# Two transformer blocks on one core: gathers issued from a loop, with other loop bounds on VectorE and TensorE

### What is the reference?

```python
def peer_ffn(x, w_query, sub_keys, expert_u, expert_v):
    ...
        s_top, i_top = lax.top_k(sc, PEER_TOPK)
        cand = s_top[:, :, 0, :, None] + s_top[:, :, 1, None, :]
        cand_idx = i_top[:, :, 0, :, None] * PEER_NKEYS + i_top[:, :, 1, None, :]
        ...
        best, pos = lax.top_k(cand, PEER_TOPK)
        eidx = jnp.take_along_axis(cand_idx, pos, axis=-1)
        g = jax.nn.softmax(best, axis=-1)
        u = jnp.take(expert_u, eidx, axis=0)
        h = jax.nn.gelu(jnp.einsum('thkd,td->thk', u, xb))
        vv = jnp.take(expert_v, eidx, axis=0)
        return jnp.einsum('thk,thkd->td', (g * h.astype(jnp.float32)).astype(xb.dtype), vv)
```

### What was edited?

GpSimd's 16 heads become: head 0 written out, a loop of 7 trips with two heads each (1 to 14), and head 15 written out. A loop needs fixed addresses, so the table of indices for all 16 heads becomes two tables of one head, used in turn, by GpSimd and by VectorE's `select`. Each gather in the loop waits on a value computed from the trip count, and a `sem_inc` on a new semaphore, on which nothing waits, stands ahead of it. VectorE's loop goes over heads 8 to 13 in 3 trips, and `first_tile_out`, which adds and hands out tile 0, comes after the loop and not after head 8. TensorE's `add_rows` can take a part of a head: heads 6 and 7 of tile 0 become a loop of 3 trips with 8 rows each and 8 rows written out, and tile 1 becomes 8 rows written out, a loop of 14 trips of 8 rows, and 8 rows written out.

```diff
--- before.py
+++ after.py
@@ -195,7 +195,7 @@
         cand = at("cand", T + 512, [P, TOPK * TOPK])
         cand_rest = at("cand_rest", T + 768, [P, TOPK * TOPK])
         hit = at("hit", T + 1024, [P, TOPK, TOPK])
-        expert = at("expert", T + 1280, [P, TB * PEER_HEADS, TOPK], u32)
+        expert = [at(f"expert{i}", T + 1280 + TOPK * i, [P, TOPK], u32) for i in range(2)]
         diag = [at(f"diag{i}", T + 1536 + 128 * i, [P, P]) for i in range(4)]
         tk_top = sb("tk_top", [P, 2, TOPK])
         tk_ix = sb("tk_ix", [P, 2, TOPK], u32)
@@ -256,7 +256,7 @@
         half_added = sem("half_added")
         soft_ready, gelu_done, wgt_done, diag_ready = sem("soft_ready"), sem("gelu_done"), sem("wgt_done"), sem("diag_ready")
         out_ready, stored = sem("out_ready"), sem("stored")
-        dve_held = sem("dve_held")
+        dve_held, pool_held = sem("dve_held"), sem("pool_held")
         dve_step, pool_step = sem("dve_step"), sem("pool_step")
 
         class Steps:
@@ -459,25 +459,38 @@
             query_remainders(0, range(4))
 
             LAST = TB * PEER_HEADS - 1
-            for n in range(TB * PEER_HEADS):
-                pool.wait_ge(expert_ready, n + 1)
-                for k in range(TOPK):
-                    pool.wait_ge(row_free, n * TOPK + k + 1)
-                    if n == 0 and k == 0:
-                        pool.wait_ge(g_filled[1], C_OUT2 + 1)
-                    if n == 0 and k == 6:
-                        pool.wait_ge(g_filled[1], FILLED_FIRST)
-                    if n == 0 and k == 7:
-                        pool.wait_ge(squared, ALL_SQUARES)
-                    whole = n < LAST or k < APART
-                    nc.gpsimd.indirect_dma_start(
-                        out=uv_ring[k % RING][:, 0:(2 * D if whole else D)], out_offset=None, in_=peer_uv,
-                        in_offset=bass.IndirectOffsetOnAxis(ap=expert[:, n, k:k + 1], axis=0),
-                    ).then_inc(row_landed[k % RING], 16)
+
+            def gather(k, par, width=2 * D):
+                nc.gpsimd.indirect_dma_start(
+                    out=uv_ring[k % RING][:, 0:width], out_offset=None, in_=peer_uv,
+                    in_offset=bass.IndirectOffsetOnAxis(ap=expert[par][:, k:k + 1], axis=0),
+                ).then_inc(row_landed[k % RING], 16)
+
+            pool.wait_ge(expert_ready, 1)
+            for k in range(TOPK):
+                pool.wait_ge(row_free, k + 1)
+                if k == 0:
+                    pool.wait_ge(g_filled[1], C_OUT2 + 1)
+                if k == 6:
+                    pool.wait_ge(g_filled[1], FILLED_FIRST)
+                if k == 7:
+                    pool.wait_ge(squared, ALL_SQUARES)
+                gather(k, 0)
+            with pool.Fori(0, PEER_HEADS - 1) as i:
+                for j in range(2):
+                    pool.wait_ge(expert_ready, i * 2 + (j + 2))
+                    for k in range(TOPK):
+                        pool.wait_ge(row_free, i * (2 * TOPK) + ((j + 1) * TOPK + k + 1))
+                        pool.sem_inc(pool_held, 1)
+                        gather(k, 1 - j)
+            pool.wait_ge(expert_ready, LAST + 1)
+            for k in range(TOPK):
+                pool.wait_ge(row_free, LAST * TOPK + k + 1)
+                gather(k, 1, 2 * D if k < APART else D)
             for k in range(APART, TOPK):
                 nc.gpsimd.indirect_dma_start(
                     out=uv_ring[k % RING][:, D:2 * D], out_offset=None, in_=peer_uv,
-                    element_offset=D, in_offset=bass.IndirectOffsetOnAxis(ap=expert[:, LAST, k:k + 1], axis=0),
+                    element_offset=D, in_offset=bass.IndirectOffsetOnAxis(ap=expert[1][:, k:k + 1], axis=0),
                 ).then_inc(v_landed[k - APART], 16)
 
 
@@ -1469,7 +1482,7 @@
                         me.link(V.tensor_tensor(hit[:], hit[:], tk_ixf[:, a, :].unsqueeze(1).to_broadcast([P, TOPK, TOPK]), ALU.mult))
                         me.link(V.tensor_reduce(picked[:, a, :], hit[:], axis=AX.X, op=ALU.add))
                     me.link(V.scalar_tensor_tensor(out=eidx_f[:], in0=picked[:, 0, :], scalar=float(NKEYS), in1=picked[:, 1, :], op0=ALU.mult, op1=ALU.add))
-                    V.tensor_copy(expert[:, ds(n, 1), :].rearrange("p a k -> p (a k)"), eidx_f[:]).then_inc(expert_ready, 1)
+                    V.tensor_copy(expert[par][:], eidx_f[:]).then_inc(expert_ready, 1)
 
             def dots(n, par, b, rows):
 
@@ -1533,17 +1546,15 @@
             remainders = {0: {4 + 2 * q: (1, q) for q in range(4)}, 1: {9 + 2 * q: (2, q) for q in range(4)}, 3: {9 + 2 * q: (3, q) for q in range(4)}}
             dve.wait_ge(lo_ready, 4 * (M_SECOND + 1))
             for n in range(PEER_HEADS):
+                steps = me.n
                 expert_head(n, n % 2, 0, scores=late_scores.get(n, ()), parts_at=(3, 5, 7, 9) if n == 1 else (1, 3, 5, 7), after=remainders.get(n, {}))
-            expert_head(8, 0, 1)
-            first_tile_out()
-            steps = me.n
-            expert_head(9, 1, 1)
             PER = me.n - steps
-            with dve.Fori(0, 2) as i:
+            with dve.Fori(0, 3) as i:
                 me.enter(i, 2 * PER)
                 for par in range(2):
-                    expert_head(i * 2 + (10 + par), par, 1)
-            me.leave(2, 2 * PER)
+                    expert_head(i * 2 + (PEER_HEADS + par), par, 1)
+            me.leave(3, 2 * PER)
+            first_tile_out()
             expert_head(14, 0, 1)
             expert_head(15, 1, 1, next_head=False)
             last_tile_out()
@@ -1979,10 +1990,10 @@
                 second_part(q, 1)
 
 
-            def add_rows(b, i, begin=False, end=False, after={}):
-
-                for k in range(TOPK):
-                    pe.wait_ge(diag_ready, i * TOPK + (b * ROWS + k + 1))
+            def add_rows(b, i, begin=False, end=False, after={}, first=0, rows=TOPK, at=0):
+
+                for k in range(first, first + rows):
+                    pe.wait_ge(diag_ready, i * rows + (b * ROWS + (k + 1 if rows == TOPK else at + k - first + 1)))
                     last_head = end and b == TB - 1
                     if last_head and k >= APART:
                         pe.wait_ge(v_landed[k - APART], 16)
@@ -2014,14 +2025,15 @@
             add_rows(0, 3, after={0: part(2, 2, 1), 3: part(2, 3, 1), 6: turned(2, 1), 8: scored(2, 1), 12: part(3, 0, 0), 14: part(3, 1, 0)})
             add_rows(0, 4, after={0: part(3, 2, 0), 2: part(3, 3, 0), 5: turned(3, 0), 7: scored(3, 0), 9: part(3, 0, 1), 12: part(3, 1, 1)})
             add_rows(0, 5, after={0: part(3, 2, 1), 3: part(3, 3, 1), 6: turned(3, 1), 8: scored(3, 1)})
-            add_rows(0, 6)
-            add_rows(0, PEER_HEADS - 1, end=True)
+            with pe.Fori(0, 3) as i:
+                add_rows(0, i, rows=RING, at=6 * TOPK)
+            add_rows(0, 0, end=True, first=RING, rows=RING, at=(PEER_HEADS - 1) * TOPK + RING)
             for b in range(TB):
                 pe.wait_ge(g_free[2 + b], FREED_SECOND[b] + 3)
-            add_rows(1, 0, begin=True)
-            with pe.Fori(0, PEER_HEADS - 2) as i:
-                add_rows(1, i + 1)
-            add_rows(1, PEER_HEADS - 1, end=True)
+            add_rows(1, 0, begin=True, rows=RING)
+            with pe.Fori(0, 2 * PEER_HEADS - 2) as i:
+                add_rows(1, i, rows=RING, at=RING)
+            add_rows(1, 0, end=True, first=RING, rows=RING, at=ROWS - RING)
 
 
 NAMES = ["x", "x_t", "gain_cols", "w_in", "att_sinks", "w_att_o", "w_ret_o", "w_out", "norm_ffn", "w_gate", "w_up", "w_down",
```

### What does the profiler show before the change?

How to read it: one execution, slowest core, us unless ns; L and a number is a source line. 1 busy time by engine, 2 the same in 40 slices (tenths; PEclk the granted TensorE clock), 3 DMA queues, 4 the chain that set the end, 5 groups by cost and what they waited for, 6 DMA issues and landing times.

```text
span 1193.7 us, 12629 instructions
## 1 busy us (share of the span) xinstructions
PE 1052.5 (88%) x3792; PEld 660.8 (55%) x3792; DVE 808.8 (68%) x1678; ACT 613.5 (51%) x1347; POOL 330.9 (28%) x287
## 2 busy tenths in 40 slices
PE   6999999999999999988989998878777776878777
PEld 5788878888878877875445444423222332333232
DVE  4763667765555588878587786766776677667754
ACT  6464554554545467735564655445444444543453
POOL 1000000100000000034355454554544445545441
PEclk9999999999999999999999999999999999999999
DMA  8453337955625754529999999999999999999996
GB/s 317 142 186 131 124 125 243 311 179 187 197 91 177 256 182 159 194 110 421 416 421 422 421 421 421 421 421 422 420 422 422 417 409 420 400 412 422 422 422 276
DMA packets 95684, 369.53 MB, mean 310 GB/s; under 512 B 6592, under 2 KB 30152, under 8 KB 62992
## 3 DMA queue, kind: packets, MB, share of 16 engines
q0 software_dynamic: 38464, 273.46, 55.5%
q1 hardware_dynamic: 57168, 95.44, 23.9%
HBM read 367.81 MB, written 1.06 MB: 309 GB/s over the span
## 4 chain that ended last, share of the span: by engine, by line
PE 51%; DMA 24%; DVE 16%; ACT 4%; issue 4%; POOL 1%; DVEq 0%; SPq 0%; ACTq 0%
DMA uv_ring<-in_peer_uv,expert 24%; PE gemm L1990 13%; PE gemm L1581 11%; PE gemm L1583 11%; PE gemm L1582 11%; DVE uv_ring L1479 5%; PE trb L1575 2%; DVE w_lo L938 1%; DVE hit L1467 1%; POOL uv_ring L473 1%; DVE hit L1469 1%; PE mmb L1661 1%; DVE picked L1470 1%; ACT w_hi L500 1%; ACT diag L896 1%
## 5 line engine op out<-in xcount | busy, mean ns | idle before, releaser
L1990 PE MATMUL gemm<-uv_ring,diag 128*128 128x512 f32 x1024 | 490.8, 621 | 115.7 <-ACT diag L896 113.7
L1479 DVE CUSTOM_DVE_ANT_0 uv_ring<-uv_ring,xn 128x1024 f32<-128x1024 f32 x256 | 309.9, 1222 | 150.7 <-DMA uv_ring<-in_peer_uv,expert 147.7
L1990 PEld LDWEIGHTS gemm<-uv_ring,diag 128*128 128x128 f32 x1024 | 188.7, 195 | 392.7 <-ACT diag L896 221.2
L473 POOL DMA_INDIRECT uv_ring<-in_peer_uv,expert x256 | 314.2, 1227 | 329.4 <-PE gemm L1990 306.3
L938 DVE TENSOR_TENSOR w_lo<-raw,w_hi 128x1024 fp32r<-128x1024 f32 (+1 forms) x184 | 193.2, 1061 | 149.3 <-ACT w_hi L500 148.8
L500 ACT ACTIVATE w_hi<-raw 128x1024 fp32r<-128x1024 f32 (+1 forms) x184 | 168.7, 927 | 181.1 <-PE gemm L1583 178.9
L1581 PE MATMUL gemm<-w_hi,hT_hi 128*128 128x512 f32 (+1 forms) x592 | 243.5, 411 | 13.2 <-DVE w_lo L938 12.8
L1583 PE MATMUL gemm<-w_hi,hT_lo 128*128 128x512 f32 (+1 forms) x592 | 228.6, 386 | 0.0
L1582 PE MATMUL gemm<-w_lo,hT_hi 128*128 128x512 f32 (+1 forms) x592 | 228.3, 386 | 0.0
L890 ACT ACTIVATE hid_g<-hid,scales 128x1 f32<-128x1 f32 x256 | 75.0, 293 | 296.5 <-DVE hid L1479 295.0
L1581 PEld LDWEIGHTS gemm<-w_hi,hT_hi 128*128 128x128 f32 x592 | 112.0, 189 | 42.3 <-DVE w_lo L938 14.2
(11 more groups left out here) (244 smaller groups left out, 860.1 us busy)
## 6 DMA issues: line engine op xcount, KB each, us to landing
raw<-in_w_in SPq DMA_DIRECT2D x31, 1024.0 KB, 5.1
raw<-in_w_gate SPq DMA_DIRECT2D x22, 512.0 KB, 4.0
raw<-in_w_up SPq DMA_DIRECT2D x22, 512.0 KB, 5.0
raw<-in_w_down SPq DMA_DIRECT2D x22, 512.0 KB, 3.3
raw<-in_w_out SPq DMA_DIRECT2D x8, 1024.0 KB, 5.2
raw<-in_peer_w_query SPq DMA_DIRECT2D x8, 1024.0 KB, 5.1
uv_ring<-in_peer_uv,expert POOLq DMA_INDIRECT x258, 12.7
raw<-in_w_ret_o SPq DMA_DIRECT2D x4, 1024.0 KB, 5.1
```

Source lines behind the costliest of these rows:

```text
L473: nc.gpsimd.indirect_dma_start(out=uv_ring[k % RING][:, 0:(2 * D if whole else D)], out_offset=None, in_=peer_uv, in_offset=bass.IndirectO ...
L1479: V.tensor_tensor_reduce(out=u_row, in0=u_row, in1=xn[:, b, :], scale=1.0, scalar=0.0, op0=ALU.mult, op1=ALU.add, accum_out=hid[par][:, k: ...
L1990: last = nc.tensor.matmul(gemm[2 * b + n][:], diag[k % 4][:], uv_ring[k % RING][:, D + n * CHUNK:D + (n + 1) * CHUNK], start=(begin and k ...
```

### How long did it take before?

| what | value |
|---|---|
| time, median of 3 runs | 1195.79 us (1195.31 to 1196.01) |
| profiled execution, its own time | 1195.79 us |
| span in the trace | 1193.7 us |
| instructions in the trace | 12,629 |
| TensorE busy | 1052.5 us (88%) |
| VectorE busy | 808.8 us (68%) |
| ScalarE busy | 613.5 us (51%) |
| GpSimd busy | 330.9 us (28%) |
| DMA, all queues | 369.53 MB |

### What was predicted before the run?

The prediction took the gathers as the bound from about 560 to 1,180 us and summed 1195.8 + 1.4 (heads 8 and 9 in VectorE's loop) + 1.8 (loop jumps) = 1199.0 us, range 1193.5 to 1206.

### Faster or slower?

About level: a run takes 0.18% less time than it did.

| | before | after |
|---|---|---|
| time, median of 20 runs | 1195.46 us (1194.51 to 1196.86) | 1193.41 us (1192.05 to 1194.60) |
| ratio | | 0.9982, 95% interval 0.9976 to 0.9988 |
| profiled execution, its own time | 1195.79 us | 1192.74 us |
| span of the profiled execution | 1193.7 us | 1191.0 us |
| instructions in the trace | 12,629 | 13,209 |

What follows compares the result with a forecast made beforehand.

Steps and rivals of the forecast that it cites:

- the gathers are the bound, and the engines have slack: From about 560 to 1,180 us: 256 gathers, 268 MB, set the time at 423 GB/s; TensorE, VectorE, ScalarE and GpSimd have slack.
- undisturbed GB/s: Transfer rate of a stretch without disturbance, 423 GB/s; time lost elsewhere was counted as the shortfall from it.
- the four stretches of 386 to 399 GB/s: In heads 10 to 13, VectorE's loop: 386, 388, 399 and 397 GB/s, claimed as 3.5 us lost, 0.87 us per head.
- +1.4 us for heads 8 and 9 in VectorE's loop: Heads 8 and 9 join VectorE's loop and lose transfer time as looped heads do: 0.9 + 0.5 us more.
- the dips: Stretches during the gathers where the queues move less than 423 GB/s; 3.5 us in heads 10 to 13.
- +1.8 us for the jumps of TensorE's and GpSimd's loops: TensorE's jump between rows 8 and 9, GpSimd's every second head: 0.1 to 0.2 us lost per head, about ten heads.
- the strongest way to the other side: GpSimd's long straight program fetches code through full queues; its compact loop returns 3.5 us: 1192.4 us; chance of faster 0.15.

### Why was the prediction wrong?

**The main cause.** The kernel became 2.05 us faster (1195.46 to 1193.41 us, ratio 0.9982), where 1199 us was forecast, because VectorE's loop now takes six heads in place of four. VectorE's program has two heads less written out, and the traces show that it is read in two blocks fewer while the gathers run: from 624 us on, of the groups of 8 gathers that take 19.86 us undisturbed, 6 land late in place of 8, each with such a read. Each such read of 8 KB sets back one of the 16 DMA engines by about 1.0 us, always the one whose packets land last: the read itself takes 0.33 us, and the gather's packet behind it 0.97 us in place of 0.31. This engine's last packet sets the end of the kernel. With VectorE's loop alone the kernel took 1193.34 us (ratio 0.9982, 0.9973 to 0.9991), with GpSimd's loop alone 1196.11 us, with TensorE's row loops alone 1195.67 us. With 256 useless instructions added to VectorE's written-out part the changed kernel had two such reads more and three more late groups and went back to 1195.95 us. VectorE's loop also moves the 512 KB store of tile 0 by 200 us; that gave nothing, as the group of gathers with the store was 2.15 us late before and 2.09 us late with VectorE's loop alone.

**Right: the gathers are the bound, and the engines have slack.** The prediction had register arithmetic and jumps in GpSimd's loop fall into its waiting. GpSimd's register arithmetic and its jumps cost nothing that can be measured: its loop alone had a ratio of 1.0004 (0.9995 to 1.0013).

**Wrong: "undisturbed GB/s" as the measure of the path.** The prediction took the four stretches of 386 to 399 GB/s as 3.5 us lost by the kernel, and priced everything by them. But GB/s is a sum over 16 DMA engines, and a gather has landed only when the last of them has. On that last engine these dips cost the kernel before about 0.5 us: the groups of 8 gathers around them land on time, except for one that is 1.46 us late, of which 1.0 us goes with a program read. In a stretch at 307 GB/s, in the kernel with GpSimd's loop alone, the rows still landed 2.45 to 2.47 us apart: DMA engines that were ahead stood idle, and the last one did not. The measure that counts is the step from landing to landing as VectorE sees it, 2.48 us, and the places where it is longer: 3.46 us behind the program read at 893.2 us of the changed kernel.

**Wrong: +1.4 us for heads 8 and 9 in VectorE's loop.** The prediction charged each head that goes into the loop with a share of the dips, 0.87 us. This step had the sign reversed. A looped head does cost VectorE more (113 to 116 executed instructions against 85 to 89 in a written-out head), but VectorE waits for the gathers in most rows, 121.0 us from 664 to 1172 us in the changed kernel and 119.4 us before, and hides it. A written-out head costs program reads, which nothing hid here: the part priced at +1.4 us gave -2.2 us alone (1193.34 against 1195.54 us).

**Wrong: +1.8 us for the jumps of TensorE's and GpSimd's loops.** It was an estimate of 0.1 to 0.2 us of lost transfer a head, from no measured row, over about ten heads. The part with TensorE's loop by 8 rows had a ratio of 1.0003 (0.9994 to 1.0012), which is 0.4 us with 1.4 us as the upper end; GpSimd's was 0.5 us with 1.6 us as the upper end, neither to be told from nothing. In the kernel with both the whole gain of VectorE's loop was still there (1193.41 against 1193.34 us), so together they cost nothing that these runs can tell from zero.

**Half right: the strongest way to the other side.** The prediction named program reads through the full queues as the way to a faster kernel, at 1192.4 us. The mechanism was near, the engine and the sign by which to know it were wrong. It blamed GpSimd's program, which was not the cause: with GpSimd's heads written out there is one read more, at 863 us before, and the gathers are not late by it. And it took the dips for the trace of those reads, when the dips only moved (from 4.45 to 3.15 us in sum) and did not come back with GpSimd's loop alone (4.14 us in sum, and no time gained).

**Luck.** The change stayed within 0.2% of the old time, an outcome that the prediction held likely (0.42). It is no support for its working: the forecast loss and the measured gain belong to different mechanisms, and both are small.

**What the size rests on.** From the landing of the first gather to that of gather 248 the kernel before took 632.9 us and the changed one 630.4 us, 2.5 us less. From 624 us on the groups of 8 gathers with a read of VectorE's take 9.57 us more than 19.86 us each before and 6.88 us more after, 2.7 us less: two groups fewer at about 1.0 us each, 0.5 us of a dip that met one of them before, and 0.3 us less in the first of them (0.65 against 0.96 us). All other groups are 0.3 us later after.

The Trainium skill, "Runtime: NRT & Kernel Launch", section "Instruction fetch mechanics", says that a taken branch out of the two blocks at hand forces a read before the engine goes on, and that kernels prefer to be written out for this reason. In this loop the jumps back forced no read: with the change VectorE read nothing of its program between 893 and 1113 us, while its loop ran to about 1106 us. A trip of two heads is 227 or 228 executed instructions, fewer than the 256 that two blocks of 128 would hold (an estimate from the size of an instruction in the Trainium skill and the 8,192 bytes of a read). So looping saved reads, and the kernel became 2.2 us faster with two written-out heads fewer.

Open is why the gather's packet behind a read of VectorE's takes 0.97 us, and why all of VectorE's reads fell on the engine that was last anyway, or made it so; the packets don't name their engine. Nor do they name the engine whose program they carry. That the reads are VectorE's was worked out from their spacing in VectorE's instructions (112 to 145) and then borne out by taking code from VectorE (six late groups in place of eight) and giving it back (eight, and one more at 603 us).

### What carries over to other kernels?

Where all DMA engines are full for a long stretch, ask for the last one. Look at the stretch behind the last issue in single microseconds: a DMA share near 1/16 says that one engine carries the end, and what loads that engine alone is then worth its full time, however few its bytes. Here that was the program reads of one engine, VectorE; those of ScalarE and GpSimd, of the same size, cost nothing. A dip in GB/s counts only if the landings that an engine waits for move apart as well. Where the late landings go with an engine's program reads and that engine has slack, put it into a loop whose body needs no new reads, even at the price of more executed instructions.

### What was not expected of the hardware?

- An 8 KB read of VectorE's program, packet time 0.31 to 0.33 us, set back the last of 16 saturated DMA engines by about 1.0 us, in every kernel and at nearly every such read from 677 us on (from 603 us on with the added code). The gather's packet of 8,192 bytes behind it took 0.96 to 0.97 us in place of 0.31. Behind the other engines' reads of the same size on that queue, which did not delay the last engine, it took 0.64 to 0.78 us.
- The engine that was last stayed so: 1.7 us behind the median at 604 us, 5.1 us at 1170 us, in the kernel before. It gained nothing back; the others lost time in the dips.
- The 512 KB store of tile 0 cost the gathers 1.2 us on the median DMA engine, wherever it was put (at 906 to 928 us before, at 1106 to 1128 us after). On the last engine that group was 2.1 to 2.2 us late; a read of VectorE's program fell into it in all six kernels, and by the packets it accounts for about 1.0 us of it.
- Where a low clock of TensorE fell mattered for the dips. At 1014.6 us, before, TensorE had idled for 2.3 us behind VectorE's selection when the clock went to 1.2 GHz, for 3.4 us, on rows 8 and 9 of a head (counted from 0), and GpSimd then waited 4.9 us for a row slot; 388 GB/s followed. Low clocks around row 8 at 974 and 1056 us were followed by 386 and 397 GB/s. Those at 1090 us, on rows 6 and 7, and at 1110 us, on rows 14 and 15, left no dip; behind one at 929 us, on rows 6 and 7 too, there were 410 GB/s.
